# Two in-place products of a chain merged into one VectorE instruction that follows the product of slots 6 and 8

## What was changed

The products "slot 4 times slot 2" and "slot 8 times slot 6", two instructions of 512 columns each, become one instruction of 1024 columns with a stride of four slots. It stands where the first of them stood, directly behind the product that writes slots 6 and 8, and waits for that one. The last product, "slot 8 times slot 4", now stands where it stood, behind the first `e` item. `s_loc` counts 4 for each step where it counted 5.

```diff
-         ("loc", 1, 2), ("score", 2, 1), ("score", 2, 2), ("gap", 0, 1), ("loc", 1, 3), ("val", 0, 0), ("e", 0, 0),
-         ("loc", 1, 4), ("sig", 2, 1), ("sig", 2, 2), ("gap", 0, 2), ("score", 2, 3), ("tt", 1, 0), ("sig", 2, 3),
+         ("loc", 1, 2), ("score", 2, 1), ("score", 2, 2), ("gap", 0, 1), ("val", 0, 0), ("e", 0, 0),
+         ("loc", 1, 3), ("sig", 2, 1), ("sig", 2, 2), ("gap", 0, 2), ("score", 2, 3), ("tt", 1, 0), ("sig", 2, 3),
...
                     elif part == 2:
-                        e.wait_ge(s_loc, 5 * k + 1)
-                        e0.tensor_tensor(out=f[:, 4, :], in0=f[:, 4, :], in1=f[:, 2, :],
-                                         op=ALU.mult).then_inc(s_loc, 1)
-                    elif part == 3:
-                        e.wait_ge(s_loc, 5 * k + 2)
-                        e0.tensor_tensor(out=f[:, 8, :], in0=f[:, 8, :], in1=f[:, 6, :],
+                        e.wait_ge(s_loc, 4 * k + 2)
+                        e0.tensor_tensor(out=f[:, 4:9:4, :], in0=f[:, 4:9:4, :], in1=f[:, 2:7:4, :],
                                          op=ALU.mult).then_inc(s_loc, 1)
                     else:
-                        e.wait_ge(s_loc, 5 * k + 4)
+                        e.wait_ge(s_loc, 4 * k + 3)
                         e0.tensor_tensor(out=f[:, 8, :], in0=f[:, 8, :], in1=f[:, 4, :],
```

More of the change, by code:

```diff
@@ L1175, in tensor_program @@
                         e.wait_ge(s_zero, 1)
-                    e.wait_ge(s_loc, 5 * k + 5)
+                    e.wait_ge(s_loc, 4 * k + 4)
                     e.wait_ge(s_xc, k)
```

## The program it belongs to

```python
def stick_breaking_attention(q, k, v):
    """A[t,s] = sigmoid(z_ts) * prod_{s<j<t} (1 - sigmoid(z_tj)), strictly causal"""
    ...
        z = jnp.einsum('bqhd,bkhd->bhqk', qb, kb,
                       preferred_element_type=jnp.float32) * scale
        ...
        log_fail = jnp.where(mask, jax.nn.log_sigmoid(-z), 0.0)
        after = lax.cumsum(log_fail, axis=3, reverse=True) - log_fail
        log_a = jax.nn.log_sigmoid(z) + after
        a = jnp.where(mask, jnp.exp(log_a), 0.0)
        outs.append(jnp.einsum('bhqk,bkhd->bqhd', a.astype(v.dtype), vb))
```

## Where the time went without the edit

| | |
|---|---|
| time, median of 3 runs | 1778.63 us (1775.03 to 1929.93) |
| the profiled execution's own time | 1780.79 us |
| its span on the slowest core | 1779.3 us |
| TensorE busy in matmuls | 1549.5 us (87%) |
| VectorE busy | 1185.0 us (67%), 1949 instructions |
| ScalarE busy | 1019.0 us (57%) |
| GpSimd busy | 355.9 us (20%) |
| chain that ended last | PE 60%, DVE 10%, ACT 9%, issue 9% |

### Profiler output for the unedited kernel

The page is one execution under the profiler, slowest core; times in us unless marked ns, Lnnn a source line. Parts: engine busy times, 40 slices in busy tenths (PEclk is TensorE's granted clock), DMA queues, the critical chain, the costliest instruction groups (busy, mean ns, idle before and its releaser), DMA issues.

```text
span 1779.3 us, 40516 instructions; the slowest of 8 cores (1764.9 to 1779.3 us)
## 1 busy us (share of the span) xinstructions
PE 1549.5 (87%) x14344; PEld 843.7 (47%) x14344; DVE 1185.0 (67%) x1949; ACT 1019.0 (57%) x1447; POOL 355.9 (20%) x526
## 2 busy tenths in 40 slices
PE   2798889998899898988869878799999999999996
PEld 0443444443343343434324334466666666666663
DVE  1357888889999989999978868434434443443443
ACT  1366677877878877878768868233333233323331
POOL 2111222331332323333231221210100000010000
PEclk9899999999999989999989989699999999999998
DMA  9773423455253325232364344452222222222220
GB/s 204 204 150 76 94 58 75 99 85 87 74 81 68 86 38 87 45 56 39 70 99 103 76 129 146 115 147 68 79 70 76 98 80 70 68 80 69 80 73 36
DMA packets 94467, 157.40 MB, mean 88 GB/s; under 512 B 22528, under 2 KB 64064, under 8 KB 92224
## 3 DMA queue, kind: packets, MB, share of 16 engines
q1 hardware_dynamic: 72624, 109.71, 20.1%
q0 software_dynamic: 21648, 45.10, 16.9%
HBM read 187.26 MB, written 29.39 MB: 122 GB/s over the span
## 4 chain that ended last, share of the span: by engine, by line
PE 60%; DVE 10%; ACT 9%; issue 9%; POOL 4%; DMA 4%; SPq 3%; DVEq 0%; ACTq 0%; POOLq 0%
PE BG L1247 10%; PE Z L1261 10%; PE PX L1220 6%; PE Z L1155 6%; PE BG L1006 5%; PE BG L1019 4%; ACT FT L1436 4%; PE PX L1285 3%; PE PX L976 3%; DVE MS L1633 2%; DVE XT L1669 2%; PE PX L1179 2%; ACT FT L1470 2%; DMA yscr<-XT 2%; PE PX L1185 2%
## 5 line engine op out<-in xcount | busy, mean ns | idle before, releaser
L1436 ACT ACTIVATE FT<-Z 128x1024 f16<-128x1024 f32 x576 | 569.3, 1028 | 148.6 <-PE PX L1220 81.1
L1491 ACT ACTIVATE MS<-BG 128x512 f32<-128x512 f32 x128 | 76.4, 597 | 337.0 <-PE BG L1247 336.8
L1220 PE MATMUL PX<-FT,BIG 128*64 128x256 f16 x2304 | 245.2, 297 | 17.5 <-DVE FT L1648 7.1
L1247 PEld LDWEIGHTS BG<-MS,BIG 128*128 128x128 bf16 x4096 | 241.9, 98 | 31.2 <-issue 1.5
L1247 PE MATMUL BG<-MS,BIG 128*128 128x128 bf16 x4096 | 252.0, 220 | 1.1 <-DVE MS L1573 1.1
L891 POOL COPY MS<-MS 128x4 f16<-128x4 f16 x112 | 128.2, 1145 | 569.1 <-DVE MS L1633 569.0
L1155 PE MATMUL Z<-MS,BIG 64*128 64x256 bf16 x2304 | 214.5, 282 | 25.3 <-ACT FT L1436 24.5
L1633 DVE TENSOR_TENSOR_SCAN MS<-PX,MS 128x520 f16<-128x520 f16 x144 | 177.8, 1234 | 66.4 <-PE PX L1179 64.4
L1706 DVE TENSOR_TENSOR FT<-MS 128x512 bf16<-128x512 f32 x64 | 44.3, 692 | 217.8 <-ACT MS L1491 217.8
L1220 PEld LDWEIGHTS PX<-FT,BIG 128*64 128x64 f16 x2304 | 111.9, 112 | 150.1 <-issue 129.2
L1155 PEld LDWEIGHTS Z<-MS,BIG 64*128 64x128 bf16 x2304 | 77.4, 95 | 159.1 <-issue 151.3
(11 more groups left out here) (161 smaller groups left out, 2207.1 us busy)
## 6 DMA issues: line engine op xcount, KB each, us to landing
BIG<-xkp SPq DMA_DIRECT2D x64, 512.0 KB, 4.6
FT<-g_post SPq DMA_DIRECT2D x47, 512.0 KB, 3.9
XT<-xtp POOLq DMA_DIRECT2D x20, 512.0 KB, 7.7
wuscr<-w_up POOLq DMA_DIRECT2D x32, 256.0 KB, 4.9
wdscr<-w_down POOLq DMA_DIRECT2D x32, 256.0 KB, 4.1
BIG<-wuscr SPq DMA_DIRECT2D x2, 4096.0 KB, 17.1
BIG<-wdscr SPq DMA_DIRECT2D x2, 4096.0 KB, 19.4
BIG<-w_in SPq DMA_DIRECT2D x24, 256.0 KB, 11.6
```

The costliest lines, as they stand in the source:

```text
L1220: inst = e0.matmul(OB[lo:hi, :], lhsT=FVP[pr][:, at + lo:at + hi], rhs=F[k % 3][:, slot, hh * 256:(hh + 1) * 256], start=(t == 0 and part ...
L1247: inst = e0.matmul(BG[r % 2][:, i * 128:(i + 1) * 128], lhsT=WUP[:, kc, (4 * q + i) * 128:(4 * q + i + 1) * 128], rhs=hnT[b % 2][:, kc, :] ...
L1436: e0.activation(out=F[k % 3][:, 1 + 2 * a:3 + 2 * a, :].rearrange("p j (h t) -> p j h t", h=2), in_=Z[n % 2][:, :].rearrange("p (h j t) -> ...
```

## A guess before measuring

VectorE and TensorE were taken to limit the attention steps together, VectorE leading towards the end. Stall 0.19 minus saving 0.07 is 0.12 us, times 144 about 17 us; seven tenths, 12 us, gives 1790 us, range 1777 to 1804.

## Measured

Run time stayed within half a per cent, up by 0.38%.

The changed kernel takes 1784.24 us (median of 6 runs; the kernel before has 1776.63 us over its 6). The ratio is 1.0038 with a 95% interval of 1.0022 to 1.0054: slower by 0.38%, about 7 us. The profiled execution took 1783.41 us, with a span of 1781.9 us on its slowest core. The medians in this document are over all runs, while the runs in which one die showed a much lower granted clock (two of these six, one of the six before) are left out of every ratio.

What follows compares the result with a forecast made beforehand.

Steps and rivals of the forecast that it cites:

- The size of the pause: In each attention step on VectorE, the merged product waits for slot 6 from the instruction right ahead: a 0.19 us stall.
- The gain by one instruction fewer: On VectorE in each attention step, one product over 1024 elements replaces two over 512: 0.07 us saved, about 10 us in all.
- the share of it that reaches the end: Over the 144 attention steps, VectorE's idle time absorbs some; seven tenths of about 17 us, 12 us, seen at the end.

## Afterwards

### Why the direction was right and the size was too large

The forecast was 1790 us, 12 us more than before, within 1777 to 1804 us. The changed kernel takes 1784.24 us, about 7 us more (ratio 1.0038, interval 1.0022 to 1.0054).

**The main cause** is the wait of the merged product for the instruction directly ahead of it. In these traces VectorE starts a product that waits for nothing recent 0.08 us before the one ahead ends; the merged product starts 0.10 us after that end. The pause is 0.19 us in each of 144 steps. Two kernels with nothing merged, which differ only in which of the two narrow products comes first, show it alone: with no neighbour waiting for a neighbour the kernel takes 1.0007 times the time before (0.9996 to 1.0017), with the product of slots 8 and 6 directly behind its source 1.0049 (1.0034 to 1.0064).

**The size of the pause was right.** It was taken from a place where a product follows the mask it waits for, 0.11 us after its end; measured are 0.10 us after the end and 0.19 us in all.

**The gain by one instruction fewer was right in size on VectorE, and is only indicated in the kernel's time.** The forecast had 0.07 us per step for it. Two starts of 0.34 and 0.33 us become one of 0.60 us, which is 0.07 us. Measured from the product of slots 6 and 8 to the first spreading product, the changed kernel has 1.40 us; the kernel with the pause but two instructions has 1.46 us, and the kernel before 1.27 us. The two kernels with a pause came out at 1.0032 (1.0019 to 1.0046) merged and 1.0049 (1.0034 to 1.0064) split; the intervals overlap a little, so the gain in the time is likely and not shown.

**The step that failed is the share of it that reaches the end.** The forecast let seven tenths of the net 17 us through. It gave no working for that share, and showed VectorE in its fullest stretch alone, busy 195 of 200 us. Measured is about three tenths: 7.5 of 27 us for the pause alone, and about 7 of 19 us for the change. The stretch was not typical, and it wasn't the end of the attention steps either, which go on to about 1130 us. Two other stretches of the kernel before (us, then TensorE, its weight loads, VectorE, ScalarE and GpSimd busy, granted clock, DMA share, GB/s):

```profile
300.00:500.00 200.00, 179.76 (x1641) 80.17 (x1640) 180.55 (x331) 160.63 (x227) 62.42 (x75) 0.98 0.45 85
900.00:1090.00 190.00, 159.61 (x1413) 72.19 (x1408) 147.42 (x267) 145.20 (x196) 40.70 (x50) 0.89 0.44 103
```

VectorE was busy 180.55 of 200 us in the first, which is hardly more than TensorE, and 147.42 of 190 us in the second. Where it waits for TensorE or ScalarE a little later in the step, the pause only eats into that wait. In the two kernels that differ by the pause alone, four such waits (before the scan, before the first spreading product, before the products that scale the outputs and before those that scale the keys) went from 120.1 to 100.5 us in the mean of the eight cores, so they took 19.6 of the 27 us. From the kernel before to the changed one they went from 119.1 to 105.4 us, 13.7 of 19 us. That these waits shrink is shown, and their size fits the missing seven tenths; that they are the whole of it is the reading, as each figure is from one profiled execution and no run varied the slack.

**A rival that was ruled out** is the place of the products: with both ahead of the filled-in work, and no pause, the time couldn't be told from the kernel before's (1.0007). The wide strided instruction is no cause either: it takes 692 ns where the other products of 1024 elements take 671 to 685, and the one behind it starts 0.61 us later, as behind those; 10 to 20 ns times 144 are 3 us of VectorE's time at most. And with the pause but without a merged product the kernel was slow too (1.0049).

**What the forecast didn't have** is that GpSimd's copies get shorter when VectorE pauses. Its small copy of the scan totals fell from a mean of 1145 ns to 673 ns. The Trainium skill, in GPSIMD Engine Reference, Specifications, gives GpSimd's interfaces to SBUF as shared with VectorE, with contention where a VectorE instruction has two SBUF inputs. All the products here have two, and the long copies agree with it: one of 4.26 us ended only as VectorE's products stopped. The effect on the end is small: a scan had waited for a copy for 1.3 us in all, and that went to nothing.

**What a wait costs.** The Trainium skill, in VectorE: DVE Perf Modes, The DRAIN you can't avoid, reports that a semaphore after each of eight copies in a row costs nothing extra. For the products here the measurement says otherwise, and it decides: a wait for the product directly ahead took 0.19 us, and it made a kernel 0.42% slower with not one instruction added.

### What to carry to other kernels

Before two VectorE instructions are merged, look at what the merged one waits for: it inherits the latest of the inputs, and if the instruction directly ahead writes it, the pause (0.19 us here) can be more than the instruction saved (0.07 us). An independent instruction placed between them hides the wait, but only if it isn't one that some other engine feeds just in time. With the merged product moved behind the first spreading product, VectorE stood 56.6 us in front of that one in place of 11.1 us, and the kernel was 1.2% slower than before the change. For the share of a stall that reaches the end, weigh the engine's idle time in every stretch of the loop and not in the fullest one alone.

### What the runs showed of the hardware that was not expected

GpSimd's copy of 128x4 elements took 0.51 us in some steps of the kernel before and 4.26 us in others, and the long ones go with what VectorE does at the time: with VectorE's products following without a pause one lasted 4.26 us and ended 0.06 us after VectorE had stopped; with one pause per step in the same work, for 0.10 us of which VectorE stands idle, one ended in the pause, after 1.11 us. The mean of the 112 copies went from 1145 to 673 ns. The longest fell from 4595 to 2041 ns. Why other copies take 0.51 us amid the same products stays open.

A product that waits for its neighbour also shows some 8 ns more busy time. With the two products unmerged and slot 8's first, the product of slots 8 and 6 has a mean of 425 ns behind its source, and the other products of 512 elements 416 to 418 ns. The merged product has 692 ns behind its source, and 683 ns where other products stand between them.
